# Products of constants on TensorE in the waits of the RMS norms

**Profiler page.** One profiled execution on the slowest core, in us unless ns is written; L12 is line 12 of the kernel. 1 busy time (PEld: TensorE's weight loads), 2 busy tenths in 40 slices (PEclk: granted clock), 3 DMA queues, 4 the chain that ended last, 5 costly groups with the idle time before them and its releaser, 6 DMA issues. The chain is left out here.

```text
span 3137.6 us, 38874 instructions
## 1 busy us (share of the span) xinstructions
PE 2926.3 (93%) x16104; PEld 2457.6 (78%) x16104; DVE 1456.8 (46%) x1618; ACT 1102.9 (35%) x1505; POOL 86.3 (3%) x89
## 2 busy tenths in 40 slices
PE   5988999999999899999998968899999999899999
PEld 5978999998986578887766767688787787678877
DVE  5474332233513634444476645544445865543322
ACT  3443332222232224331254434333223336444311
POOL 0000000001300000000000010000002000000000
PEclk8989999999999999999999989999999999899999
DMA  3202332322221035555432220355465221033322
GB/s 115 75 28 72 90 94 73 92 91 88 81 81 56 27 91 141 159 155 155 130 93 67 74 48 27 107 159 159 141 184 111 86 94 32 14 94 94 89 83 82
DMA packets 409452, 292.70 MB, mean 93 GB/s; under 512 B 24867, under 2 KB 388196, under 8 KB 409330
## 3 DMA queue, kind: packets, MB, share of 16 engines
q1 hardware_dynamic: 403506, 286.89, 31.5%
q0 software_dynamic: 1600, 3.55, 0.8%
q10 hardware_dynamic: 4224, 0.52, 0.1%
HBM read 286.26 MB, written 4.13 MB: 93 GB/s over the span
## 5 line engine op out<-in xcount | busy, mean ns | idle before, releaser
L197 DVE TENSOR_TENSOR w_lo<-w_raw,w_hi 128x2048 fp32r<-128x2048 f32 (+3 forms) x237 | 499.1, 2106 | 544.7 <-ACT w_hi L191 544.5
L191 ACT ACTIVATE w_hi<-w_raw 128x2048 fp32r<-128x2048 f32 (+3 forms) x237 | 416.0, 1755 | 278.0 <-PE ps L272 176.7
L270 PE MATMUL ps<-ffn_h_hi,w_hi 128*128 128x264 f32 (+1 forms) x1056 | 341.5, 323 | 6.5 <-DVE ffn_h_lo L380 6.5
L272 PE MATMUL ps<-ffn_h_hi,w_lo 128*128 128x264 f32 (+1 forms) x1056 | 340.7, 323 | 0.0
L271 PE MATMUL ps<-ffn_h_lo,w_hi 128*128 128x264 f32 (+1 forms) x1056 | 340.4, 322 | 0.0
L270 PE MATMUL ps<-up_act_hi,w_hi 128*128 128x512 f32 (+1 forms) x880 | 313.1, 356 | 18.1 <-PEq L655 18.1
L271 PE MATMUL ps<-up_act_lo,w_hi 128*128 128x512 f32 (+1 forms) x880 | 311.6, 354 | 0.0
L272 PE MATMUL ps<-up_act_hi,w_lo 128*128 128x512 f32 (+1 forms) x880 | 311.4, 354 | 0.0
L270 PE MATMUL ps<-up_h_hi,w_hi 128*128 128x512 f32 x704 | 279.9, 398 | 7.4 <-DVE up_h_lo L382 7.1
L271 PE MATMUL ps<-up_h_lo,w_hi 128*128 128x512 f32 x704 | 279.7, 397 | 0.0
L272 PE MATMUL ps<-up_h_hi,w_lo 128*128 128x512 f32 x704 | 279.5, 397 | 0.0
(11 more groups left out here) (539 smaller groups left out, 5444.6 us busy)
## 6 DMA issues: line engine op xcount, KB each, us to landing
mod_raw<-in_w_ada_dram SPq DMA_DIRECT2D x128, 384.0 KB, 4.3
w_raw<-in_ffn_w_gu_dram SPq DMA_DIRECT2D x88, 512.0 KB, 5.2
w_raw<-in_w_ffn_in_dram SPq DMA_DIRECT2D x88, 512.0 KB, 5.2
w_raw<-in_ret_w_in_dram SPq DMA_DIRECT2D x24, 1024.0 KB, 5.2
w_raw<-in_ffn_w_down_dram SPq DMA_DIRECT2D x32, 704.0 KB, 5.0
w_raw<-in_w_ffn_out_dram SPq DMA_DIRECT2D x32, 704.0 KB, 5.0
w_raw<-in_dsw_w_in_dram SPq DMA_DIRECT2D x18, 1024.0 KB, 5.1
w_raw<-in_gdn_w_in_dram SPq DMA_DIRECT2D x16, 1024.0 KB, 6.0
```

The lines of the kernel that those rows point to most:

```text
L191: self.nc.scalar.activation(self.w_hi[:, s, 0:w.size], self.raw[:, s, 0:w.size], ACT.Copy).then_inc(self.hi_ready, 1)
L197: self.nc.vector.tensor_tensor(self.w_lo[:, s, 0:w.size], self.raw[:, s, 0:w.size], self.w_hi[:, s, 0:w.size].bitcast(F32), ALU.subtract). ...
L270: nc.tensor.matmul(out, w_hi, h_hi, start=first, stop=False)
L272: return nc.tensor.matmul(out, w_lo, h_hi, start=False, stop=last)
```

**Old kernel.**

- median of 3 runs: 3138.92 us (3138.74 to 3140.26)
- profiled execution, its own time: 3139.49 us
- its span, from the first to the last instruction: 3137.6 us
- TensorE (PE) busy: 2926.3 us, 93%
- VectorE (DVE) busy: 1456.8 us, 46%
- ScalarE (ACT) busy: 1102.9 us, 35%
- mean granted TensorE clock: 0.962
- DMA, mean over the span: 93 GB/s

**Task.**

```python
def _rmsnorm(x, gain):
    xf = x.astype(F32)
    y = xf * lax.rsqrt(jnp.mean(xf * xf, axis=-1, keepdims=True) + RMS_EPS)
    return (y * gain.astype(F32)).astype(x.dtype)
...
h = h + _mixer_rglru_swa(_rmsnorm(h, mix_norm_ab[j]), ...)   # then _mixer_retention
h = h + _swiglu(_rmsnorm(h, ffn_norm[layer]), ffn_w_gu[layer], ffn_w_down[layer])
...
h = (rms_norm(x, norm_mix[layer]) * (1.0 + sc1) + sh1).astype(x.dtype)
...                     # gated_deltanet_mixer, then dilated_attention_mixer
x = x + g1 * y
h = (rms_norm(x, norm_ffn[layer]) * (1.0 + sc2) + sh2).astype(x.dtype)
x = x + g2 * swiglu(h, w_ffn_in[layer], w_ffn_out[layer])
```

**Patch.**

`keep_busy` issues products of two constant tiles (the identity and the ones, 128x128 float32) into PSUM bank 0, which nobody reads before it is written anew. `end_tensor` calls it with the M output chunks of a projection's weight tile (1, 2 or 4): 2M products once the last group but one has left PSUM, M + 3 once the last one has, and 4 after the sums. Seven of the eight norms of x get M; the first, at the start of the program, has none. `chunk_ready` issues 7 ahead of the wait for a stage's first chunk, at all eight.

```diff
+    def keep_busy(self, pe, products, bank=0):
+        for _ in range(products):
+            self.nc.tensor.matmul(self.ps[:, bank, 0:P], self.ident[:], self.ones[:], start=True, stop=True)
...
-    def end_tensor(self, pe):
+    def end_tensor(self, pe, M=0, outs=0):
         K, nc = self.K, self.K.nc
         rows, w = self.rows, width(self.cols)
+        if M:
+            pe.wait_ge(K.psum_free, outs - 1)
+            K.keep_busy(pe, 2 * M)
+            pe.wait_ge(K.psum_free, outs)
+            K.keep_busy(pe, M + 3)
         pe.wait_ge(self.S["added"], self.n["added"] + DC)
         for b in range(self.blocks):
             mm = nc.tensor.matmul(K.ps[0:rows, 5, b:b + 1], self.acc[:, b * rows:(b + 1) * rows], K.ones[:, 0:1],
                                   start=True, stop=True)
         mm.then_inc(self.S["sums"], 1)
+        if M:
+            K.keep_busy(pe, 4)
         pe.wait_ge(self.S["spread"], self.n["spread"] + 1)
...
     def chunk_ready(self, pe, c):
+        if c == 0:
+            self.K.keep_busy(pe, 7)
         pe.wait_ge(self.S["lo"], self.n["lo"] + c + 1)
...
             if stats:
-                stats.end_tensor(pe)
+                stats.end_tensor(pe, M, freed + w.tiles // parts)
```

**Predicted.** The prediction took TensorE, busy for 93% of the span, as the bound. Spread 7 us, sums 2.7 us and first products 4.9 us made 14.6 us at most; three quarters, 11 us, gave 3128 us, range 3121 to 3138 us.

**After the run.** Change in run time: -0.29%.

| | before | after |
|---|---|---|
| median of 7 runs | 3139.91 us (3137.86 to 3146.08) | 3132.01 us (3126.06 to 3134.84) |
| ratio, 95% interval | | 0.9971 (0.9959 to 0.9982) |
| profiled execution, its own time | 3139.49 us | 3132.55 us |
| its span | 3137.6 us | 3130.8 us |
| mean granted TensorE clock | 0.962 | 0.972 |

The account below looks back on a forecast made before the run.

Parts of the forecast that it names:

- the waits around the norms of x let TensorE's clock fall to half, and products of constants in them hold it: At the norms of x: granted clock falls from 1.00 to 0.50 in TensorE's waits; 17 to 26 added products per norm hold it.
- The product that spreads the norm's factor takes 1.0 us less and, in three norms, the sums over the partitions 0.9 us less: At the norms: the spread gives 1.0 us each over seven, 7 us; sums 0.9 us each in three, 2.7 us.
- the first products' half speed is mostly not won back: After the norms: some 2 us each, limited by the second weight tile's low half; 4.9 us counted over seven norms.
- three quarters of the 14.6 us: Over seven norms: thin batches doubtfully hold the clock everywhere, so 11 us of at most 14.6 us was counted.
- the bound: At seven norms with the clock held: 7 us spread, 2.7 us sums, 4.9 us first products, together 14.6 us at most.
- nothing for the stages between the norms: Between the norms: the forecast counted gains at the norms only and gave these stages no term.
- a product costs 0.11 us, so every batch fits into its wait: In the waits at the norms: batches take 0.2 to 0.9 us, twice that at 0.50; almost none lands on the path.
- the mechanism named as the way to a slower kernel: At eight norms: clock falls, added products at 0.22 us delay sums and first chunks 0.5 to 1 us: 3145 us; slower 0.06.

**Why the prediction was right in its range and wrong in two of its terms.**

The forecast was 3128 us (3121 to 3138); the kernel took 3132.0 us. What was won at a norm is read from the time between two weight splits on VectorE, one ahead of the norm and one behind it.

- **Forecast: the waits around the norms of x let TensorE's clock fall to half, and products of constants in them hold it.** Right, and this is the main cause. The kernel went from 3139.9 to 3132.0 us (ratio 0.9971, 0.9959 to 0.9982), and its stretches at half clock around seven norms from 88.7 to 27.2 us. With the same products streaming one column in place of 128 it took 3138.0 us against 3138.2 us before: the clock fell again at all seven norms and nothing was won. The Trainium skill, "TensorE: Matmul & The Clock Gate", section "What's actually happening", says that the default state is throttled and activity releases it; the trace agrees (0.50 in the waits before, 1.00 in three of seven norms after).
- **Forecast: the product that spreads the norm's factor takes 1.0 us less and, in three norms, the sums over the partitions 0.9 us less.** Right where the clock held: the spread took 1.13 us for 2.07 us, the sums 1.05 us for 1.87 us.
- **Forecast: the first products' half speed is mostly not won back, as the second weight tile's low half is not ready sooner.** Right. TensorE's wait for that half grew from 0.5 to 5.3 us. With Copy for Silu in the feed-forwards, which leaves the gate linear and takes a table load of 1.28 us from ScalarE's path to it, the wait fell to 1.0 us and the kernel to 3121.4 us, while the same edit of the kernel before brought 3 us (3136.1 us). Part of both gains lies in other stages, so the norms tell more: at the feed-forwards' four the change won 4.8 us with Silu and 8.8 us with Copy. The Trainium skill, "ScalarE: Activation LUTs", section "What ACT_TABLE_LOAD costs", gives about 1283 ns for the load itself; the trace agrees with 1.28 us.
- **Forecast: 11 us, three quarters of the 14.6 us that a clock held at all seven norms would give, as it will fall in some.** It held in three of seven, and the norms won 10.0 us by the profile, with another 0.5 us at the start. No row gave the three quarters; it was a guess, and that it came so near is in part luck. With larger batches (3M and 3M + 1 products for 2M and M + 3, and 18 for 7 ahead of the gated delta rule) the clock held in all seven, and they won 13.0 us: the bound was sized well.
- **Forecast: nothing for the stages between the norms.** This step failed, and it made the total 3 us too high (7.9 us by the medians for 11): these stages took 3.8 us longer in the profile after. About 1 us of that is TensorE's pace in the fourth feed-forward (below). Falls of the clock elsewhere are another part: outside the seven norms and the start it was at 0.50 for 133.1 us, against 126.4 us before. In the first mixer and in the gated delta rule, where such a stretch was 3.4 us longer after, the stage lost 0.8 and 0.7 us there. Whether the change causes this is not shown. The same stages took 4.4 us less than before in the profile with one-column products, 0.7 us more with the seven products ahead of the chunks alone, and 9.5 us more with the larger batches (143.3 us at 0.50), and only one profile of each kernel was read.
- **Forecast: a product costs 0.11 us, so every batch fits into its wait.** This step failed. I took it from 32 transposes in 3.68 us, which are one record each. A float32 product is two: seven took 1.80 us at full clock, 0.26 us each, and 3.33 us at half clock. Where the clock had fallen, the seven products filled the wait and put the first chunk off: it began 3.45 us after the spread for 2.66 us ahead of retention. With the seven products ahead of the first chunk alone the delay was there too (3.97 for 3.14 us at the second feed-forward), and the kernel still gained 3.0 us (3135.2 against 3138.2 us), since the clock was back for the chunks. With one-column products, where the clock gave nothing back, the seven norms took 3.7 us longer. So the mechanism named as the way to a slower kernel, delays by the added products at the low clock, does occur; in the changed kernel it costs less than the clock brings.

With the batches around the sums alone the kernel took 3132.3 us, 5.8 us less than the one before. The intervals of the two parts overlap, but by the profiles the seven norms won 6.4 us with these batches alone and 3.3 us with the seven products alone: the larger part of what the norms give lies in the batches around the sums. In that run the clock fell in the wait after the spread instead.

**What to carry to other kernels.**

Where TensorE waits a few microseconds between two dense stages, read the granted clock of the stretch behind the wait, not only the wait: products of constants in an idle bank can hold it. Here 128 columns each did so in three of seven norms, one column each in none (larger batches held it in all seven). Size a batch so that it ends before the real operand comes, also when it runs at half clock. Count the gain from the next thing that TensorE would wait for; here the second weight tile took most of what the faster first tile gave. Price an added product by a row of the same type and shape: a float32 product of this kernel shows as two records, and four of them took 1.14 us with 128 columns each and 1.03 us with one. Before a few us of difference are put down to an edit, compare the stages that it doesn't touch: here they moved by up to 4 us the one way and 9 us the other between single profiles.

**What was not expected of the hardware.**

- TensorE's records alone don't tell whether the clock holds. One-column products and their weight loads kept PE busy for 0.85 and PEld for 0.76 of 1 us of the profile (from 1164 us), and right after it the spread took 2.07 us at a clock of 0.50.
- The same batches with the same gaps held the clock in one execution and not in another. At the norm ahead of retention the clock fell in the changed kernel and the spread took 2.13 us; in the changed kernel with Copy it held and the spread took 1.16 us, after the same idle times of 0.36 and 0.26 us. The two kernels differ only in the activation of the feed-forwards. The Trainium skill, "TensorE: Matmul & The Clock Gate", section "What's actually happening", calls the gate's window free-running, so that a change of clock depends on where work meets it; these two executions agree with that, though no run moved the phase on purpose. The first lines are of the changed kernel, the last three of the same with Copy:

```profile
659.32 1.16 PE L257 MATMUL ps<-ones,ident 128*128 128x128 f32 x8 [0.36 <-DVE x_stream L592]
660.74 1.10 PE L324 MATMUL ps<-ones,up_work 128*88 128x1 f32 x12 [0.26 <-DVE up_work L310]
```
```profile
659.73 1.16 PE L257 MATMUL ps<-ones,ident 128*128 128x128 f32 x8 [0.36 <-DVE x_stream L592]
661.15 1.10 PE L324 MATMUL ps<-ones,up_work 128*88 128x1 f32 x12 [0.26 <-DVE up_work L310]
663.56 1.16 PE L331 MATMUL ps<-up_work,ones 88*128 88x264 f32 x4 [0.32 <-DVE up_work L347]
```

- At full clock TensorE has more than one pace. In the fourth feed-forward's products, 18 weight tiles took 200.0 us in the profiles of the kernel before, the same with Copy, and the one-column kernel, and 201.0 us in those of the other five kernels, with the granted clock at 1.00 in both. The same window of 199 us, before and then after, holds 858 and 854 products:

```profile
2792.00:2991.00 199.00, 199.00 (x858) 160.89 (x857) 65.35 (x54) 75.34 (x70) 0.00 (x0) 1.00 0.33 92
```
```profile
2792.00:2991.00 199.00, 199.00 (x854) 160.54 (x854) 64.77 (x53) 74.97 (x69) 0.00 (x0) 1.00 0.31 86
```

What sets the pace was not tried; it cost the changed kernel 1 us in this stage.
